# First attention: stationary values, a turned-back output, and crossed halves for the keys' values

### What is the reference?

```
s = q k^T / 8 over each branch (window, dilation)
p = exp(s - max);  l = sum(p);  acc = p v
o = num / den                       # the three branches merged, (S, 512)
attn = rms_norm(o, attn_out_gain)
scan: S_t = S_{t-1} diag(w_t) - (S_{t-1} kk_t)(kk_t a_t)^T + v_t k_t^T;  y_t = S_t r_t
mixed = concat(attn, rw) @ w_out    # rw: the scan's output, normalised and gated
```

### What does the change do?

`values` now handles both heads of a pair for one query tile: 64 columns of Vn are stationary, the turned weights of PT1 move (128 columns), and the two heads write the lower and upper half of the partitions of bank 7. The output thus lies features by queries; ScalarE copies it to OT1 after each pair of heads, TensorE turns it back (`turn_pair`), and VectorE divides as before. PT1 has four buffers rather than two, and the steps at which values, pair outputs and the mixing norm's squares are done move. In `key_values` odd heads' results go to the other half of the partitions, all four quadrants following one another, and ScalarE copies them in three pieces rather than one. VectorE drains before the first transposition of blocks 1 to 3.

```diff
 def key_values(i):                              # TensorE
-    for pair in (same_first[0:2], same_first[2:4]):
-        for p in range(HP):
-            for c, e in pair:
-                m = mm(ps[half[c], 2 + e, p * N:(p + 1) * N], KA[i][half[c], e, p, 0, :],
-                       Vb[i % 2][half[c], e * HP + p, :], start=True, stop=True)
+    for p in range(HP):
+        for c, e in all_tiles:
+            m = mm(ps[half[c ^ e], 2 + e, p * N:(p + 1) * N], KA[i][half[c], e, p, 0, :],
+                   Vb[i % 2][half[c], e * HP + p, :], start=True, stop=True)
...
-def values(m):
-    p, t, e = m // 8, m // 2 % TT, m % 2
-    if m % 8 == 0:
+def values(n):
+    p, t = n // TT, n % TT
+    if t == 0:
         after("o1_ready", p)
-    pe.wait_ge(sm["pt_ready"], m + 1)
+    pe.wait_ge(sm["pt_ready"], 2 * n + 2)
     for j in range(t + 1):
-        k = mm(ps[:, 7, e * 256 + t * N:e * 256 + (t + 1) * N], PT1[:, m % 2, j * P:(j + 1) * P],
-               Vn[:, j, p * P + e * N:p * P + (e + 1) * N], start=j == 0, stop=j == t)
-    k.then_inc(sm["pv_done"], 1)
+        for e in range(2):
+            k = mm(ps[half[e], 7, t * P:(t + 1) * P], Vn[:, j, p * P + e * N:p * P + (e + 1) * N],
+                   PT1[:, n % 2, e, j * P:(j + 1) * P], start=j == 0, stop=j == t)
+    k.then_inc(sm["pv1_done"], 1)
+
+def turn_pair(p):
+    pe.wait_ge(sm["ot_ready"], p + 1)
+    for t in range(TT):
+        k = nc.tensor.transpose(ps[:, 7, t * P:(t + 1) * P], OT1[:, t * P:(t + 1) * P], ident[:, :])
+    k.then_inc(sm["ot_turned"], 1)
 def attend(m):
+    if m and m % 2 == 0 and m <= 4 * H:
+        values(m // 2 - 1)
     if m < 4 * H:
         turn_weights(m)
-    if 0 < m <= 4 * H:
-        values(m - 1)
+    if m > 1 and m % 8 == 1 and m <= 4 * H + 1:
+        turn_pair(m // 8 - 1)
...
 def key_values(i):                              # ScalarE
     act.wait_ge(sm["gv_done"], i + 1)
-    af(KG[i % 2][:, :, N:2 * N].rearrange("q (e p) n -> q e p n", e=2),
-       pair(2, 256).rearrange("q e (p n) -> q e p n", n=N), ACT.Copy).then_inc(sm["gv_ready"], 1)
+    for dst, src, e in placed:
+        m = af(KG[i % 2][dst, e * HP:(e + 1) * HP, N:2 * N], ps[src, 2 + e, 0:256].rearrange("q (p n) -> q p n", n=N), ACT.Copy)
+    m.then_inc(sm["gv_ready"], 1)
...
 def turned_weights(m):
-    if m > 1:
-        act.wait_ge(sm["pv_done"], m - 1)
-    af(PT1[:, m % 2, 0:w], ps[:, 6, 0:w], ACT.Copy).then_inc(sm["pt_ready"], 1)
+    if m > 3:
+        act.wait_ge(sm["pv1_done"], m // 2 - 1)
+    af(PT1[:, m // 2 % 2, m % 2, 0:w], ps[:, 6, 0:w], ACT.Copy).then_inc(sm["pt_ready"], 1)
+def pair_values(p):
+    act.wait_ge(sm["pv1_done"], TT * (p + 1))
+    if p:
+        act.wait_ge(sm["ot_turned"], p)
+    af(OT1[:, :], ps[:, 7, :], ACT.Copy).then_inc(sm["ot_ready"], 1)
 def attend(m):
...
-    if m in (33, 34):
-        mix_squares(2 * (m - 33))
-    if m == 34:
+    if m and m % 8 == 0 and m <= 4 * H:
+        pair_values(m // 8 - 1)
+    if m in (34, 35):
+        mix_squares(2 * (m - 34))
+    if m == 35:
         mix_norm()
...
 def first_inverse(i):                           # VectorE
+    if i:
+        dve.drain()
...
 def pair_output(p):
-    dve.wait_ge(sm["pv_done"], 8 * p + 8)
+    dve.wait_ge(sm["ot_turned"], p + 1)
...
-                    ps[:, 7, :].rearrange("q (e t n) -> q e t n", e=2, n=N),
+                    ps[:, 7, :].rearrange("q (t e n) -> q e t n", e=2, n=N),
...
 def attend(m):
-    if m and m % 8 == 0 and m <= 4 * H:
+    if m > 1 and m % 8 == 1 and m <= 4 * H + 1:
         pair_output(m // 8 - 1)
```

More of the change, by code:

```diff
@@ L89, in program @@
             r("w_raw_rest", [P, KT * GW - 4 * HP * CH - 10 * H])
-            PT1 = r("PT1", [P, 2, S])
-            r("w_hi_rest", [P, 2 * KT * GW - 2 * S])
+            PT1 = r("PT1", [P, 2, 2, S])
+            r("w_hi_rest", [P, 2 * KT * GW - 4 * S])
             On1 = r("On1", [P, TT, 512])
@@ L182, in program @@
                 lncount = r3("lncount", [P, S])
+                OT1 = r3("OT1", [P, S])
             with ExitStack() as s3:
@@ L270, in program @@
             "bias_built", "p_scaled", "s_done", "max_ready", "p_ready", "p_turned", "pt_ready",
-            "pv_done", "o1_ready", "o_sd", "o_scaled", "o_turned", "mix_f32", "window_ready", "pooled",
+            "pv1_done", "ot_ready", "ot_turned", "pv_done", "o1_ready", "o_sd", "o_scaled", "o_turned", "mix_f32", "window_ready", "pooled",
             "wb_hi", "wb_lo", "half_hi", "half_lo", "d_hi", "s_sum", "u_ready", "c_added", "a_ready", "t_sum", "t_pool", "t_hi", "t_lo",
@@ L1770, in turned_keys @@
                    ps[:, 3, :].rearrange("q (p e n) -> q p e n", e=2, n=N), ACT.Copy).then_inc(sm["bt_ready"], 1)
+            low, high = slice(0, CH), slice(CH, P)
+            placed = ((slice(0, P), slice(0, P), 0), (low, high, 1), (high, low, 1))
             def key_values(i):
                 act.wait_ge(sm["gv_done"], i + 1)
-                af(KG[i % 2][:, :, N:2 * N].rearrange("q (e p) n -> q e p n", e=2),
-                   pair(2, 256).rearrange("q e (p n) -> q e p n", n=N), ACT.Copy).then_inc(sm["gv_ready"], 1)
-            low, high = slice(0, CH), slice(CH, P)
-            placed = ((slice(0, P), slice(0, P), 0), (low, high, 1), (high, low, 1))
+                for dst, src, e in placed:
+                    m = af(KG[i % 2][dst, e * HP:(e + 1) * HP, N:2 * N], ps[src, 2 + e, 0:256].rearrange("q (p n) -> q p n", n=N), ACT.Copy)
+                m.then_inc(sm["gv_ready"], 1)
             def solved(i, b):
@@ L1818, in turned_weights @@
                 act.wait_ge(sm["p_turned"], m + 1)
-                if m > 1:
-                    act.wait_ge(sm["pv_done"], m - 1)
-                af(PT1[:, m % 2, 0:w], ps[:, 6, 0:w], ACT.Copy).then_inc(sm["pt_ready"], 1)
+                if m > 3:
[6 more added lines that the diff above has]
+                af(OT1[:, :], ps[:, 7, :], ACT.Copy).then_inc(sm["ot_ready"], 1)
             def mix_squares(t):
                 act.wait_ge(sm["o1_ready"], HP)
-                act.wait_ge(sm["pv_done"], 4 * H)
+                act.wait_ge(sm["pv1_done"], 2 * H)
                 for c in range(t, t + 2):
-                    af(PT1[:, c % 2, :], On1[:, c, :], ACT.Square, accum_out=osq1[:, c:c + 1])
+                    af(PT1[:, 0, c % 2, :], On1[:, c, :], ACT.Square, accum_out=osq1[:, c:c + 1])
                     act.drain()
@@ L1930, in turned_weights2 @@
                 act.wait_ge(sm["p_turned"], 4 * H + m + 1)
-                act.wait_ge(sm["pv_done"], 4 * H + m // 2)
+                act.wait_ge(sm["pv_done"], m // 2)
                 af(PT2[:, m % 2, 0:w], ps[:, 6, 0:w], ACT.Copy).then_inc(sm["pt_ready"], 1)
@@ L1943, in tick @@
                     p = (n - 12) // 8
-                    act.wait_ge(sm["pv_done"], 4 * H + TT * (p + 1))
+                    act.wait_ge(sm["pv_done"], TT * (p + 1))
                     af(qkT[:, p, :], ps[:, 7, :], ACT.Copy).then_inc(sm["mix_f32"], 1)
```

### What did one profiled run look like?

How to read it: one execution, slowest core, us unless ns; L and a number is a source line. 1 busy time by engine, 2 the same in 40 slices (tenths; PEclk the granted TensorE clock), 3 DMA queues, 4 the chain that set the end, 5 groups by cost and what they waited for, 6 DMA issues and landing times.

```text
span 1238.2 us, 26863 instructions
## 1 busy us (share of the span) xinstructions
PE 1205.6 (97%) x11189; PEld 1103.8 (89%) x11189; DVE 871.9 (70%) x1153; ACT 664.1 (54%) x1154; POOL 420.7 (34%) x345
## 2 busy tenths in 40 slices
PE   8999999998999999999999999999999999999998
PEld 6777797787898999999999997866889999999997
DVE  6678646566468689887895666435576897888953
ACT  4555536557355447456475544544454474564652
POOL 7022226333005247267261141000052472672500
PEclk9999999999999999999999999999999999999999
DMA  6223300002343233333344232122232333333331
GB/s 203 69 68 102 102 2 2 4 3 81 131 150 121 69 103 104 102 103 113 92 171 154 77 107 82 35 69 86 69 101 70 103 103 103 103 107 99 103 120 69
DMA packets 103231, 113.10 MB, mean 91 GB/s; under 512 B 2099, under 2 KB 97381, under 8 KB 103110
## 3 DMA queue, kind: packets, MB, share of 16 engines
q1 hardware_dynamic: 103030, 111.12, 28.4%
q0 software_dynamic: 80, 0.26, 0.1%
HBM read 107.18 MB, written 4.19 MB: 90 GB/s over the span
## 4 chain that ended last, share of the span: by engine, by line
PE 84%; DVE 7%; ACT 4%; issue 2%; DVEq 1%; ACTq 1%; POOL 1%; POOLq 0%
PE ps L627 8%; PE ps L628 7%; PE ps L629 7%; PE ps L718 5%; PE ps L719 5%; PE ps L720 5%; PE ps L591 4%; PE ps L593 4%; PE ps L592 4%; PE ps L773 3%; PE ps L775 3%; PE ps L774 3%; PE ps L678 1%; PE ps L680 1%; PE ps L679 1%
## 5 line engine op out<-in xcount | busy, mean ns | idle before, releaser
L627 PE MATMUL ps<-w_hi,a_hi 128*128 128x256 f32 x640 | 179.5, 280 | 0.3
L628 PE MATMUL ps<-w_lo,a_hi 128*128 128x256 f32 x640 | 178.8, 279 | 0.0
L629 PE MATMUL ps<-w_hi,a_lo 128*128 128x256 f32 x640 | 178.5, 279 | 0.0
L2065 DVE TENSOR_TENSOR w_lo<-w_raw,w_hi 128x2048 fp32r<-128x2048 f32 (+1 forms) x43 | 98.1, 2282 | 45.5 <-ACT w_hi L1398 45.2
L627 PEld LDWEIGHTS ps<-w_hi,a_hi 128*128 128x128 f32 x640 | 120.2, 188 | 1.2 <-DVE w_lo L2194 1.1
L628 PEld LDWEIGHTS ps<-w_lo,a_hi 128*128 128x128 f32 x640 | 120.3, 188 | 0.1
L629 PEld LDWEIGHTS ps<-w_hi,a_lo 128*128 128x128 f32 x640 | 120.3, 188 | 0.0
L718 PE MATMUL ps<-th,w_hi 128*128 128x256 f32 x384 | 109.2, 284 | 1.6 <-ACT tmp L1496 1.6
L720 PE MATMUL ps<-th,w_lo 128*128 128x256 f32 x384 | 107.9, 281 | 0.0
L719 PE MATMUL ps<-tl,w_hi 128*128 128x256 f32 x384 | 107.8, 281 | 0.0
L2173 DVE TENSOR_TENSOR w_lo<-w_raw,w_hi 128x1024 fp32r<-128x1024 f32 (+1 forms) x72 | 100.0, 1403 | 4.4 <-ACT w_hi L1471 4.4
(11 more groups left out here) (467 smaller groups left out, 3885.2 us busy)
## 6 DMA issues: line engine op xcount, KB each, us to landing
w_raw<-w_ffn_up_dram SPq DMA_DIRECT2D x16, 1024.0 KB, 5.7
w_raw<-w_ffn_down_dram SPq DMA_DIRECT2D x16, 1024.0 KB, 5.3
w_raw<-w_up_dram SPq DMA_DIRECT2D x16, 1024.0 KB, 5.8
w_raw<-w_down_dram SPq DMA_DIRECT2D x16, 1024.0 KB, 5.2
w_raw<-w_in_first_dram SPq DMA_DIRECT2D x12, 1024.0 KB, 5.4
w_raw<-w_out_dram SPq DMA_DIRECT2D x8, 1024.0 KB, 5.2
xn<-x_dram SPq DMA_DIRECT2D x8, 512.0 KB, 6.0
w_raw<-w_in_dram SPq DMA_DIRECT2D x4, 1024.0 KB, 6.3
```

Source lines behind the costliest of these rows:

```text
L627: mm(o, hi[:, hb + k, tok], whi, start=first and own and k == ks[0], stop=False, skip_group_check=True)
L628: mm(o, hi[:, hb + k, tok], wlo, start=False, stop=False, skip_group_check=True)
L629: m = mm(o, lo[:, hb + k, tok], whi, start=False, stop=last and k == ks[-1], skip_group_check=True)
L2065: v.tensor_tensor(w_lo[:, g % 2, :, 0:n], w_raw[:, g % 2, :, 0:n], w_hi[:, g % 2, :, 0:n].bitcast(F32), ALU.subtract).then_inc(sm["w_lo_re ...
```

### How long did it take before?

| | |
|---|---|
| median of 3 | 1240.69 us (1240.66 to 1241.28) |
| profiled execution: time, span | 1239.91 us, 1238.2 us |
| granted TensorE clock, mean | 0.997 of full speed |
| PE busy | 1205.6 us (97%), 11189 matmuls |
| DVE busy | 871.9 us (70%) |
| ACT busy | 664.1 us (54%) |
| POOL busy | 420.7 us (34%) |
| stretch 205 to 236 us: PE, DVE, ACT busy | 28.96, 16.88, 18.42 us of 31.00 |
| stretch 262 to 290 us: PE, DVE, ACT busy | 26.32, 17.62, 16.60 us of 28.00 |

### What was predicted before the run?

TensorE was taken to bound the steady levels: its balance of -4.3 us, about -3.2 on the path, with +1.0 for ScalarE and -0.6 at the tail, gave -2.8 us, so 1237.9 us, range 1235.0 to 1241.0.

### Faster or slower?

Run time stayed within half a per cent, up by 0.21%.

The changed kernel takes 1243.37 us (median of 20 runs, 1241.74 to 1245.67) against 1240.76 us for the kernel before on the same chip (20 runs, 1238.83 to 1242.81): ratio 1.0021, interval 1.0014 to 1.0028. It is slower by about 2.6 us; the prediction was 1237.9 us.

A forecast was written before the change was run, and what follows sets the result against it.

The forecast's parts named there:

- 1.0 us for ScalarE: In the first attention, ScalarE's two more half-height copies per block and one full copy per pair: charged +1.0 us.
- values -4.6: First attention's 160 values matmuls on TensorE, from 105 to 76 ns each in the new form: 4.6 us less.
- keys' values -1.5: Four groups of 32 matmuls on TensorE, crossing halves, 0.3 to 0.45 us less each: -1.5 us.
- tail -1.0: At the tail, four squares and the 1.28 us table load spread over two levels: -1.0 us, -0.6 after a partial loss.
- what lies off the path: First block held by GpSimd and about a quarter of the values not counting: TensorE's -4.3 us becomes about -3.2.
- transposes 1.8: Sixteen added TensorE transposes of the attention's output, four taking 0.44 us: +1.8 us.
- the later division 0.4: At the tail, the last pair's output comes half a level later, so -1.0 us there becomes -0.6.
- in the steady levels TensorE is what ends last: First attention threaded through the triangular solves: from 253 to 263 us nearly every piece of the chain is PE.
- The path to "slower": If ScalarE ended the levels, extra copies, later pair outputs and the round trip give about 1243.5 us; chance of slower 0.08.

### Why was the prediction wrong?

The main cause of the slowdown is the turn back of the attention's output, which costs more than the shorter matmuls bring: with it taken out, and the division back at its old step (the output is then divided unturned), the kernel took 1239.10 us, ratio 0.9987 (0.9978 to 0.9996), against 1.0021 (1.0014 to 1.0028) for the change as a whole. So the turn back costs about 4.2 us (0.0034 of 1240 us), and all the rest of the change brings only about 1.6 us.

The forecast of -2.8 us splits in the same way, if half of its 1.0 us for ScalarE goes to each part (an estimate): about -5.5 us for everything but the turn back (values -4.6, keys' values -1.5, tail -1.0, +1.1 for what lies off the path, +0.5 for ScalarE), and about +2.7 us for the turn back (transposes 1.8, ScalarE 0.5, the later division 0.4). Both parts failed, the first by about 3.9 us and the second by about 1.5.

- **What TensorE would save was read rightly, if a little low.** The prediction took 105 ns per values matmul down to 76 ns, 4.6 us over 160; the changed kernel's fullest groups run at 64 ns (16 in 1.02 us), its groups of eight at 74 (0.59 us). The Trainium skill's page "TensorEngine Tiling (Array Packing)", under "When to Use Tiling", names this exchange of the stationary and the moving operand with column tiling for a moving side of 64 columns; the traces agree, at 105 and 64 ns. The keys' values were sized rightly too: 0.93 us became 0.47 us, where 0.3 to 0.45 us less was forecast.
- **The first step that failed is how much of this saving reaches the time.** The prediction held that in the steady levels TensorE is what ends last, and let only about a quarter of the values lie off the path. Without the turn back, TensorE is busy for 124.18 us between 184 and 327 us of the profiled execution, against 129.25 in the kernel before: 5.1 us less, of which only about 1.6 us reach the kernel's time. In its place the trace has waits. TensorE's idle time ahead of the `carry` matmuls, which need ScalarE's copies of the solve, grew from 0.8 to 2.6 us, in the changed kernel and without the turn back alike: values matmuls that had filled this wait now stand at another step. Ahead of the turning of the keys, which needs another copy of ScalarE, it grew from 0.9 to 1.9 us without the turn back. By the middle values the keys' values alone are worth about 2.4 us, which would leave nothing for the new form of the values; no run had it alone.
- **The second step that failed is the charge for the turn back.** The prediction booked it as 1.8 us of transposes and, with the keys' extra copies, 1.0 us of ScalarE; it booked the later division only at the last pair, as 0.4 us taken off a gain at the tail. It did not ask where the division comes to stand in VectorE's order. The turned output exists only after values, ScalarE's copy (586 ns) and four transposes (0.44 us), so the division moved one step (half a level) back. There, at the second and the fourth pair, it stands ahead of the three transposes and the subtraction that TensorE's next update waits for, 0.88 and 0.86 us in the trace; before, it ran in a wait of VectorE. With the turn back taken out and only the division left late, the kernel took 1240.80 us, ratio 1.0005 (0.9996 to 1.0014), against 0.9987 with it early: about 2.2 us for the place alone. Putting the division back is no cure, though, while the copy and the turn are still made a step later: that took 1243.71 us, ratio 1.0033 (1.0020 to 1.0045).
- **The rest of the turn back, about 2 us (1.0005 to 1.0021), was not taken apart.** It holds the copies, the transposes, TensorE's clock and pauses of TensorE. The profiled executions point to the last two: where neither occurs, the changed kernel and the one with only the late division stay within 0.2 us of each other. In the profiled execution of the changed kernel the granted clock fell to 0.57 of full at 242 to 246 us, after TensorE had been busy for 5.04 of 7 us and had waited 1.34 us for the masking of KA, and to 0.51 at 324 to 327 us, after 0.31 us of work in 2 us; this is the lower of TensorE's two levels, 1.2 in place of 2.4 GHz, for most of those stretches. The kernel before kept 1.00 in both places. The wait alone does not decide it: the kernel with only the late division waited 1.34 us at the same place, after 4.60 of 7 us, and kept 1.00 throughout the scan; and the kernel without the turn back fell to 0.57 at 320 to 324 us. TensorE also paused for 0.53 us in the middle of a group just ahead of the second fall.
- **The clock explains a part at most.** With a few extra matmuls put into these two waits of the changed kernel, and as many ahead of block 3's values, the clock stayed at 1.00 and the kernel took 1241.22 us, ratio 1.0006, about 1.9 us less. The mean granted clock is on record for every execution: 0.9960 over the 20 executions of the changed kernel, 0.9972 over 61 of the kernel before in the later sessions, 0.9977 without the turn back, 0.9970 with only the late division. Within the changed kernel the 8 executions at 0.997 took 1242.3 us in the mean and the 6 at 0.994 or 0.995 took 1244.4. But the 32 executions of the kernel before that also had 0.997 took 1240.4 us, so at the same mean clock most of the slowdown is still there (1.9 us, or about 1.5 when the difference between the sessions is taken off, an estimate).
- **The gain at the tail came and was lost again.** The prediction expected about 0.6 us from spreading the four squares and the table load over two levels. ScalarE's copy did come earlier: from the update ahead of it to the next `double` it is 2.21 us before (292.36 to 294.57 us) and 1.69 us in the changed kernel (293.79 to 295.48). But VectorE's transposes and subtraction end the half levels on either side, and these grew from 2.95 to 3.65 us, where the late division stands in VectorE's order and ScalarE idles 1.97 us for it ahead of the squares, and from 2.29 to 2.84 us. From the first of these `double` groups to the last update the tail lost 0.7 us (7.45 against 8.18).
- **The path to "slower" was named in part, and the number was met by luck.** The prediction's own sentence on a slower outcome listed "the later pair outputs and the new round trip PE-ACT-PE-DVE at each pair" at 1243.5 us, and 1243.37 us was measured, but with a chance of 0.08. That sentence put ScalarE's keys' copies first; those are no loss: with the keys' values undone the kernel took 1244.40 us, ratio 1.0040 (1.0026 to 1.0054).

What stays open: the order of values and turned weights within a step is worth about 1.2 us by its middle value (1241.97 us with the weights turned first, ratio 1.0011), but its interval (1.0002 to 1.0020) overlaps that of the change, and the terms do not add up exactly, because several of them shift the same waits. VectorE's drain ahead of blocks 1 to 3 is in every run of the changed kernel and was not tried alone. What makes the clock fall in one execution and not in another is not known.

### What carries over to other kernels?

Busy time taken off the busiest engine is not time taken off the kernel: ask for every piece whether it stood on the path or filled a wait, and what the engine will wait for once it is gone. When a rearrangement gives one engine less work, follow its by-product to the engine that has to take it over, and look at the place in that engine's order where it will now run: 0.9 us of VectorE that filled a wait cost nothing, and the same 0.9 us one step later cost about 2.2 us over the kernel. A layout that needs a copy and a transpose to come back should be priced as a chain over all engines, not as the sum of its TensorE time. And the granted clock differs between executions of one kernel by enough to move it 2 us here, so compare it over all executions and not in one profile.

### What did the runs show of the hardware that was not expected?

Idle work paid: extra matmuls in three waits, with results that nobody reads, made the changed kernel about 1.9 us faster (ratio 1.0006 against 1.0021), while twice as many cost that gain again (1.0026). And TensorE paused in the middle of groups of equal matmuls that ran through in the kernel before, twice in the profiled execution of the changed kernel. Its chain of waits, at the first:

```profile
291.30 0.27 PE ps L1045 x17
291.57 0.88 issue
292.46 0.49 PE ps L1045 x15
```

Nothing that the profile shows was waited for; the second pause was 0.53 us at 320 us, on the path. It belongs to a place in the instruction stream: in the changed kernel and in three others that keep the turn back (the division early, the keys' values undone, the weights turned first) it comes after the 8th of the same 16 matmuls and lasts 0.28 to 0.86 us, and in the one with the smaller filling, which has 20 more matmuls in the trace ahead of it, it comes 20 matmuls earlier and lasts 0.35 us. The only transfers from 286 to 298 us are three packets of the instruction queue, 0.05 MB. The Trainium skill's page "Runtime: NRT & Kernel Launch", under "Instruction fetch mechanics", says that engines fetch instructions in blocks of 16 KiB over a DMA queue and that this is mostly hidden. Whether these pauses are such fetches was not tried; the kernel without the turn back showed none of 0.3 us or more in the scan's stage.
